# A convolution mixer with a tangent gate, an evenly spread layer norm and a re-ordered tail; inverse norms moved to ScalarE

## What was changed

- The gate is computed as (tanh(g/2) + 1) * a, which is twice a * sigmoid(g). Everything up to the layer norm carries the factor 2: biases are doubled (`bd2`), and the epsilon is four times as large.
- Every inverse norm of 128x512 is exp(-0.5 * ln(v + eps)), two ScalarE operations; the Sqrt and VectorE's reciprocal go.
- The layer norm of half 0 is spread over the slots of GLU 11 to 15, one pair of LN_chunk to a slot.
- Three output groups of half 0 are put between the pieces of the last two convolutions. The last chunk's sums go straight into the statistics matmuls.
- LN_chunk of half 1 comes with every output group from k = 7 on; the MLP's preparation begins earlier, and its statistics of tile 1 are done in the mixer.
- PSUM banks: mixer C begins at the banks that the MLP used longest ago, and uses all 8 of them in the tail.

```diff
+    def rsqrt_act(src, src_res, dst, dst_res, eps=epst):
+        sc.op("act", I("activation", out=dst, in_=src, func=AF.Ln, bias=eps[:, 0:1], scale=1.0),
+              rd=src_res + [const_res], wr=[dst_res])
+        sc.op("act", I("activation", out=dst, in_=dst, func=AF.Exp, scale=-0.5), rd=[], wr=[dst_res])
...
         bres.w = {"E_pe": sc.cnt["E_pe"]}
-        sc.op("act", I("activation", out=dst, in_=bk[:], func=AF.Sqrt, bias=epst[:, 0:1], scale=1.0),
-              rd=[bres, const_res], wr=[dst_res])
-        sc.op("dve", I("reciprocal", out=dst, in_=dst), rd=[], wr=[dst_res])
+        rsqrt_act(bk[:], [bres], dst, dst_res)
...
+            bd2 = sb("c_bd2", (128, KC), F32, ph)
+            sc.op("dve", I("tensor_scalar", out=bd2[:], in0=pv[:, bdcol:bdcol + KC], scalar1=2.0, scalar2=None, op0=ALU.mult),
                   rd=[pv_res], wr=[bsum_res])
+            sc.op("dve", I("tensor_reduce", out=bsum[:], in_=bd2[:], axis=mybir.AxisListType.X, op=ALU.add),
+                  rd=[], wr=[bsum_res])
+            gb = (bank_next[0] + 1) // 4 * 4 % 8
             hbufs = [(hTp, hTp_res), (hTq, hTq_res)]
...
-                i = glu_n[0] % 4
+                i = (gb + glu_n[0] % glu_n[1]) % 8
...
-                    sc.op("act", I("activation", out=si[:], in_=bk[1][0][:], func=AF.Sigmoid),
+                    sc.op("act", I("activation", out=si[:], in_=bk[1][0][:], func=AF.Tanh, scale=0.5),
                           rd=[bk[1][1]], wr=[sir])
-                    sc.op("dve", I("tensor_tensor", out=y[:], in0=bk[0][0][:], in1=si[:], op=ALU.mult),
+                    sc.op("dve", I("scalar_tensor_tensor", out=y[:], in0=si[:], scalar=1.0, in1=bk[0][0][:], op0=ALU.add, op1=ALU.mult),
                           rd=[bk[0][1], sir], wr=[y_res])
...
-                pr, pres = pairs[2 + n % 2], bank_res[4 + 2 * (n % 2):6 + 2 * (n % 2)]
+                pi = (gb // 2 + 2 + n % 2) % 4
+                pr, pres = pairs[pi], bank_res[2 * pi:2 * pi + 2]
...
+            def last_sums(n, t, bs):
+                h, dc = divmod(n, KC)
+                ac, ar = acc_of(n)
+                src = ac[:, t * 512:(t + 1) * 512]
+                for i in range(2):
+                    b, br = next_sq()
+                    q = (rb_persist["k"] - 1) % NSQ
+                    sq_pending.add(q)
+                    if i == 0:
+                        sc.op("act", I("activation", out=b[:], in_=src, func=AF.Copy), rd=[ar[t]], wr=[br])
+                    else:
+                        sc.op("act", I("activation", out=b[:], in_=src, func=AF.Square, bias=bd2[:, dc:dc + 1], scale=1.0),
+                              rd=[ar[t], bsum_res], wr=[br])
+                    bs[i].append((b, br, q))
 
             def LN_stat(t, bs):
                 bk = []
-                for b, br, q in bs[t]:
+                for parts in bs[t]:
                     bk.append(glu_bank())
-                    sq_pending.discard(q)
-                    sc.op("pe", I("matmul", bk[-1][0][:], lhsT=onesm[:], rhs=b[:], start=True, stop=True), rd=[br, const_res], wr=[bk[-1][1]])
+                    for j, (b, br, q) in enumerate(parts):
+                        sq_pending.discard(q)
+                        sc.op("pe", I("matmul", bk[-1][0][:], lhsT=onesm[:], rhs=b[:], start=(j == 0), stop=(j == len(parts) - 1)),
+                              rd=[br, const_res], wr=[bk[-1][1]] if j == 0 else [])
+                    bk[-1][1].w = {"E_pe": sc.cnt["E_pe"]}
                 sc.op("act", I("activation", out=mean[t][:], in_=bk[0][0][:], func=AF.Copy), rd=[bk[0][1]], wr=[mean_res[t]])
                 sq, sqr = next_sg()
                 sc.op("act", I("activation", out=sq[:], in_=bk[0][0][:], func=AF.Square), rd=[bk[0][1]], wr=[sqr])
                 sc.op("dve", I("tensor_tensor", out=rstd[t][:], in0=bk[1][0][:], in1=sq[:], op=ALU.subtract),
                       rd=[bk[1][1], sqr], wr=[rstd_res[t]])
-                sc.op("act", I("activation", out=rstd[t][:], in_=rstd[t][:], func=AF.Sqrt, bias=epst[:, 0:1], scale=1.0),
-                      rd=[const_res], wr=[rstd_res[t]])
-
-            def LN_recip(t):
-                sc.op("dve", I("reciprocal", out=rstd[t][:], in_=rstd[t][:]), wr=[rstd_res[t]])
+                rsqrt_act(rstd[t][:], [], rstd[t][:], rstd_res[t], epst4)
 
             def LN_chunk(h, dc, t, eng="dve"):
                 zb, zr = hbufs[h % 2]
                 ac, ar = acc_of(h * KC + dc)
...
-            ln_of = {12: ((0,), (1,)), 13: ((2,), (3,)), 14: ((4, 5), (6,)), 15: ((7,), ())}
+            slots = {}
+            for k in range(KC):
+                a = 2 * (KC + 3) + 1 + k
+                pair = [(0, 0), (1, 0)] if k == 0 else [(0, 1), (1, 1)] if k == 1 else [(k, 0), (k, 1)]
+                slots[divmod(a, 2)] = pair
             bs = []
             for n in range(N):
                 if n in (1, 4):
@@ -1353,13 +1380,10 @@
                 pieces = conv_pieces(n - 2) if n >= 2 else []
                 todo = [[], []]
                 if n == KC + 3:
-                    todo = [[lambda: LN_stat(0, bs)], [lambda: LN_recip(0), lambda: LN_stat(1, bs)]]
-                if n == KC + 4:
-                    todo[0].append(lambda: LN_recip(1))
-                for i, dcs in enumerate(ln_of.get(n, ())):
-                    for dc in dcs:
-                        for t in range(2):
-                            todo[i].append(lambda dc=dc, t=t: LN_chunk(0, dc, t))
+                    todo = [[lambda: LN_stat(0, bs)], [lambda: LN_stat(1, bs)]]
+                for i in range(2):
+                    for dc, t in slots.get((n, i), ()):
+                        todo[i].append(lambda dc=dc, t=t: LN_chunk(0, dc, t))
...
-            WO_n = [(0, t, dc) for t in range(2) for dc in range(KC)]
-            for n in (N - 2, N - 1):
-                run(conv_pieces(n))
+            pa, pb = conv_pieces(N - 2), conv_pieces(N - 1)
+            run(pa[:2])
+            WO_group(0, 0, 0)
+            run(pa[2:])
+            flush()
+            conv_post(N - 2)
+            WO_group(0, 0, 1)
+            run(pb[:2])
+            WO_group(0, 0, 2)
+            run(pb[2:])
+            flush()
+            conv_post(N - 1)
+            defer.clear()
+            bs = []
+            for t in range(2):
+                b = [[], []]
+                last_sums(N - 1, t, b)
+                for i, p in enumerate(LN_sums(t)):
+                    b[i] = p + b[i]
+                bs.append(b)
+            glu_n[0], glu_n[1] = glu_n[0] % 4, 8
+            late = [lambda dc=dc, t=t: LN_chunk(1, dc, t) for t in range(2) for dc in range(KC)]
+            pre = [lambda dc=dc, t=t: pre_mlp(l, t, dc, "act") for t in range(2) for dc in range(KC)]
+            for k in range(3, 4 * KC):
+                h, r = divmod(k, 2 * KC)
+                t, dc = divmod(r, KC)
                 flush()
-                conv_post(n)
+                WO_group(h, t, dc)
+                if k == 6:
+                    LN_stat(0, bs)
+                if k == 7:
+                    LN_stat(1, bs)
+                if k == 2 * KC + 1:
+                    pre_stat(0)
+                if k == 3 * KC + 4:
+                    pre_stat(1)
+                if k >= 7 and late:
+                    late.pop(0)()
+                if (KC <= k < 2 * KC or k >= 2 * KC + 2) and pre:
+                    pre.pop(0)()
             flush()
-            for j in range(3):
-                WO_group(*WO_n.pop(0))
-            bs = [LN_sums(t) for t in range(2)]
-            for j in range(3):
-                WO_group(*WO_n.pop(0))
-            for t in range(2):
-                LN_stat(t, bs)
-            late = []
-            for t in range(2):
-                late.append(lambda t=t: LN_recip(t))
-                for dc in range(KC):
-                    late.append(lambda dc=dc, t=t: LN_chunk(1, dc, t))
-            while WO_n:
-                flush()
-                late.pop(0)()
-                WO_group(*WO_n.pop(0))
-            for t in range(2):
-                for dc in range(KC):
-                    if t == 1 and dc == 0:
-                        while late:
-                            flush()
-                            late.pop(0)()
-                        flush()
-                    flush()
-                    if late:
-                        late.pop(0)()
-                        flush()
-                    WO_group(1, t, dc)
-                    if t == 1 and dc == 0:
-                        pre_stat(0)
-                    pre_mlp(l, t, dc, "act")
...
-            bank_next[0] = 4
+            bank_next[0] = (gb + glu_n[0] % 8) % 8
...
-            pre=(0, 1), statted={0: (0, 1), 1: (0, 1), 2: (0,)}[kind])
+            pre=(0, 1), statted=(0, 1))
```

More of the change, by code:

```diff
@@ L253, in build_program @@
     epst = sb("epst", (128, 1), F32)
+    epst4 = sb("epst4", (128, 1), F32)
     const_res = Res("const")
@@ L343, in build_program @@
     sc.op("pool", I("memset", epst[:], EPS), wr=[const_res])
```

(29 more changed lines are left out.)

## The program it belongs to

```python
def rmsnorm(x, g):
    return x * lax.rsqrt(jnp.mean(x * x, axis=-1, keepdims=True) + EPS) * g

def mixer_c(h, w_in, w_dw, b_dw, ln_g, ln_b, w_out):
    a, g = jnp.split(h @ w_in, 2, axis=-1)
    y = a * jax.nn.sigmoid(g)
    y = causal_depthwise_conv31(y, w_dw) + b_dw
    y = jax.nn.silu(layernorm(y, ln_g, ln_b))
    return y @ w_out

def channel_mlp(h, w1, w2):
    return jnp.square(jax.nn.relu(h @ w1)) @ w2

for i in range(4):
    x = x + mixer[i % 3](rmsnorm(x, norm_mix[i]))
    x = x + channel_mlp(rmsnorm(x, norm_mlp[i]), m_w1[i], m_w2[i])
return rmsnorm(x, norm_final)
```

## The kernel as it stood

| | |
|---|---|
| time, median of 3 runs | 3348.45 us (3348.12 to 3962.93) |
| the profiled execution | 3348.62 us, span of its slowest core 3347.0 us |
| spans of the 8 cores | 3339.8 to 3347.0 us |
| busy: PE, VectorE, ScalarE, GpSimd | 97%, 65%, 30%, 14% |
| chain that ended last | PE 87%, VectorE 7%, issue 3%, ScalarE 1%, DMA 1% |
| VectorE add of an output to x, 128x512 | x1152, mean 688 ns |
| VectorE reciprocal, 128x512 | x32, mean 3349 ns, 107.2 us in all |
| ScalarE operation with a bias, 128x512, in mixer C | 690 to 720 ns |

### One profiled run, no edit

How to read it: one execution, slowest core, us unless ns; L and a number is a source line. 1 busy time by engine, 2 the same in 40 slices (tenths; PEclk the granted TensorE clock), 3 DMA queues, 4 the chain that set the end, 5 groups by cost and what they waited for, 6 DMA issues and landing times.

```text
span 3347.0 us, 48034 instructions; the slowest of 8 cores (3339.8 to 3347.0 us)
## 1 busy us (share of the span) xinstructions
PE 3240.8 (97%) x16135; PEld 1516.9 (45%) x16135; DVE 2168.4 (65%) x3035; ACT 1002.2 (30%) x1569; POOL 480.9 (14%) x439
## 2 busy tenths in 40 slices
PE   5999999999999999999998999999999999999996
PEld 2454454444444444444564344444454454444442
DVE  5773773765669876666557766566874674656566
ACT  3430440211135521113436511114340351211115
POOL 1120022100012110001334200003020021200003
PEclk9999999999999999999998999999999999999998
DMA  8546646332311553221444222212545544422202
GB/s 181 73 51 88 85 55 76 51 42 35 45 26 26 68 71 46 31 41 18 75 84 75 38 41 36 44 20 35 92 61 72 83 70 57 76 38 40 37 13 101
DMA packets 183165, 192.50 MB, mean 58 GB/s; under 512 B 5264, under 2 KB 153872, under 8 KB 182800
## 3 DMA queue, kind: packets, MB, share of 16 engines
q0 software_dynamic: 165568, 162.03, 35.0%
q1 hardware_dynamic: 17360, 27.40, 2.7%
HBM read 343.04 MB, written 12.58 MB: 106 GB/s over the span
## 4 chain that ended last, share of the span: by engine, by line
PE 87%; DVE 7%; issue 3%; ACT 1%; DMA 1%; POOL 0%; DVEq 0%; SPq 0%; ACTq 0%; POOLq 0%
PE bank L91 87%; DVE xT L91 1%; DVE rsd L91 1%; DMA ring<-toep_b 1%; DVE c_acc L91 1%; DVE a_stats L91 1%; DVE a_vu L91 1%; DVE bank L91 1%; DVE hTp L91 1%; DVE m_hT L91 0%; ACT L91 0%; DVE b_t L91 0%; DVE a_mv L91 0%; DMA ring<-a_b_in 0%; ACT b_pooled L91 0%
## 5 line engine op out<-in xcount | busy, mean ns | idle before, releaser
L91 DVE TENSOR_TENSOR xT<-bank,xT 128x512 f32<-128x512 f32 x1152 | 785.3, 688 | 368.7 <-PE bank L91 364.3
L91 PE MATMUL bank<-hTp,ring 128*128 128x512 bf16 x4224 | 944.1, 380 | 7.0 <-DVE xT L91 6.2
L91 PE MATMUL bank<-m_aT,ring 128*128 128x512 bf16 x4096 | 908.8, 379 | 5.8 <-DVE xT L91 4.4
L91 ACT ACTIVATE m_aT<-m_rl 128x512 bf16<-128x512 f32 x512 | 320.4, 629 | 1270.2 <-DVE m_rl L91 1257.8
L91 PEld LDWEIGHTS bank<-hTp,ring 128*128 128x128 bf16 x4224 | 408.5, 98 | 485.7 <-issue 14.3
L91 PEld LDWEIGHTS bank<-m_aT,ring 128*128 128x128 bf16 x4096 | 400.5, 98 | 492.4 <-issue 13.8
L91 PE MATMUL bank<-m_hT,ring 128*128 128x512 bf16 x2048 | 452.5, 379 | 0.0
L91 PE MATMUL bank<-ring,hTp 128*128 128x512 bf16 x1536 | 340.5, 384 | 19.0 <-DVE hTp L91 19.0
L91 DVE SCALAR_TENSOR_TENSOR m_rl<-bank,rsd 128x512 f32<-128x512 f32 x256 | 175.5, 690 | 244.2 <-PE bank L91 191.9
L91 PE MATMUL bank<-a_vu,ring 128*128 128x512 bf16 x1536 | 333.5, 379 | 0.0
L91 DVE SCALAR_TENSOR_TENSOR m_rl<-bank,m_rstd 128x512 f32<-128x512 f32 x256 | 174.8, 689 | 233.8 <-PE bank L91 175.9
(11 more groups left out here) (103 smaller groups left out, 1881.3 us busy)
## 6 DMA issues: line engine op xcount, KB each, us to landing
ring<-m_w POOLq DMA_DIRECT2D x64, 1024.0 KB, 10.5
ring<-a_w_in POOLq DMA_DIRECT2D x48, 1024.0 KB, 11.0
ring<-a_w_out POOLq DMA_DIRECT2D x32, 768.0 KB, 9.6
xT<-x SPq DMA_DIRECT2D x16, 512.0 KB, 18.9
ring<-toep_b SPq DMA_DIRECT2D x128, 64.0 KB, 2.4
ring<-c_w_in POOLq DMA_DIRECT2D x8, 1024.0 KB, 10.6
out<-xT SPq DMA_DIRECT2D x16, 512.0 KB, 2.8
toep_b<-c_toep POOLq DMA_DIRECT2D x1, 4096.0 KB, 53.0
```

What stands on the lines that cost most here:

```text
L91: return lambda e: getattr(e, _method)(*args, **kwargs)
```

## Timing with the edit

Change in run time: -0.41%.

| | before | after |
|---|---|---|
| median of the timed executions | 3407.28 us (3348.12 to 3962.93, 7 runs) | 3337.23 us (3335.19 to 3953.63, 7 runs) |
| profiled execution, span of its slowest core | 3347.0 us | 3334.8 us |
| spans of the 8 cores | 3339.8 to 3347.0 us | 3325.0 to 3334.8 us |
| mean granted clock of the cores | 0.986 to 0.989 | 0.982 to 0.985 |
| PE busy, VectorE busy | 3240.8, 2168.4 us | 3260.6, 2052.9 us |

The ratio of after to before is 0.9959, 95% interval 0.9942 to 0.9976: 14 us faster, within 2%. The medians of 7 contain executions that were disturbed on one die, four of the seven of before among them; the ratio leaves them out, and so does all that follows. The sign was right and the time lies in the range, but the 26 us that were forecast are twice what came.

A forecast was written before the change was run, and what follows sets the result against it. PE, 97% busy, was taken as the bound. Gains of 14 us at mixer C's end, 6 before it, 2 at entry and next MLP, and 4 from other reciprocals sum to 26 us: 3322 us, 3308 to 3338 in 8 cases of 10.

The forecast's parts named there:

- the 26 us that were forecast: Whole kernel: the sum of the forecast gains, 14, 6, 2 and 4 us, for a time of 3322 us.
- PE is the bound, only its gaps and low clock can be won: Whole kernel: PE is 97% busy, so only its gaps and half-clock stretches can be won, most at mixer C's end.
- the term of 4 us for the reciprocals at the start, at the layer borders and ahead of the last stores: Outside mixer C: reciprocals of 3.35 us become 0.7 us and perhaps a table load, winning 4 us.
- Mixer C was to bring 22 us: Mixer C: 14 us at its end, 6 us before that, 2 us at entry and the next MLP's first matmuls.
- Entry and first half: Entry to mixer C, priced together with the first matmuls of the next MLP: 2 us won.
- the rest: Mixer C from 1745 us: 6 us won up to 1790 us, then 14 of 30 us at its end.
- The fill of the first gap: Mixer C's end, from 1790 us: three output groups fill PE's gap, busy 4.43 of 10 us; part of 14 us won.
- 9 us of waits for normalised chunks: Mixer C's end: 9 us of PE's waits for normalised chunks remain, part of the 16 of 30 us that stay.
- Tanh and Silu in one set, Ln and Exp in one set: ScalarE in mixer C: the forecast's gain supposed shared tables; the rival put each pair in different tables, giving 3355 us.
- 3355 us: Rival, GLU 11 to 15: separate tables make ScalarE hold the gates back, PE's clock falls; no chance of its own given.
- some 16 were forecast: Mixer C before its end: if Tanh and Silu share a table, some 16 of 25 table loads go; within 6 us.
- the range of 3308 to 3338 us: Whole kernel: the time lies within 3308 to 3338 us in 8 cases of 10, around 3322 us.

## Looking back

### Why the forecast of 26 us was half wrong

The main cause of the outcome is a lower granted clock in the first 240 us, which the changed kernel's own faster first norms bring on and which costs it about 20 us. By the runs: with mixer C changed and all RMS norms as before, the kernel took 3340 to 3345 us, 9 less than before; with the RMS norms made fast too, all but the first two, it took 3315 to 3319 us, 26 less again; with the first two fast as well, which is the whole change, 3335 to 3338 us, 20 more. On core 7 the changed program saves 37.9 us behind the start, but the start, where 7.9 us were won at first, ends 16.4 us behind. After the change the clock of PE is 0.81 for about 161 us from the first norms on, in 22 of 28 pairs of cores; PE then did 229 matmuls in 60 us instead of 278, and one pair is enough to set the time. With the first two norms of the program put back to Sqrt and VectorE's reciprocal, and nothing else changed, the kernel took 3315 to 3319 us in all its executions but one (3341), instead of 3337. With Ln and Exp kept and the results held back by a spare 3.35 us operation on VectorE it took 3315 to 3318 us. With only these two norms made faster in the old kernel it took 3372 to 3378 us, 0.7% longer than before (1.0052 to 1.0092). So the faster instructions do no harm; the earlier start of the work behind them does. That it is PE's work in particular is argued: VectorE's moved with it in every run. That the low clock is an accident of the chip or of another part of the change is ruled out by this.

Point by point:

- "PE is the bound, only its gaps and low clock can be won" held. The forecast looked for low clock only where the trace of before showed it, and took the clock elsewhere as given. This is the step that failed: the term of 4 us for the reciprocals at the start, at the layer borders and ahead of the last stores, which put the clock behind the start at nothing. It priced the start by the duration of the instructions taken away. The wait did shrink as it should (19.0 to 12.1 us for the first tiles, 7.9 us won by matmul 100), and then 24.3 us were lost by matmul 900 on core 7.
- The same term was too small everywhere else: by the runs above the RMS norms beside the first two brought 26 us. On core 7 the stretch from matmul 900 to the entry of mixer C gained 4.1 us, that behind mixer C 3.5 us, the final norms 7.2 and what lies behind the last matmul 3.3 us: 18.1 in all, and part of what mixer C gained comes beside it. What shrank most is PE's wait for VectorE's additions to x, over the whole span 17.3 us before, 13.4 with mixer C changed and the old RMS norms, 1.7 after. The forecast had the 17.3 us before it and priced the reciprocals without them. In the last 35 us three reciprocals of 3.35 us lay on VectorE one after the other among the last additions to x, and 10.5 us went with them up to the end of the span, more than the last one alone was worth (from matmul 16100 to the last 23.0 us, then 15.8; still 23.9 with mixer C changed and the old RMS norms).
- Mixer C was to bring 22 us, and this was too much. It brought 19.8 on core 7, but 7.1 of them are less waiting for the DMA of the banded weights (8.8 us before, 1.7 after), which most cores don't share: the six cores with all their records gained 9 to 21 us, 15 on average. Entry and first half brought 5.5 us on core 7 where 2 were given, and from a loss of 1.6 to a gain of 7.3 on the other five; the rest brought 14.3 on core 7 and 11 to 13 on the others where 20 were given. The fill of the first gap worked for the most part (PE busy 8.09 and 9.20 of 10 us at this place of the program, not 4.43), and 9 us of waits for normalised chunks were forecast in the tail and 10.7 measured for those of the second half (8.3 before).
- With all RMS norms in the old way and mixer C changed, the kernel took 3340 to 3345 us, ratio 0.9972: 9 us, not the 20 that the traces of core 7 had led to expect before this run. Core 7 gained 16.7 us, of which 7.7 are its wait for banded weights (8.8 us before, 1.1 here); the slowest core still waits 8.5 us for them, as the slowest did before. A gain read from one core is partly this wait.
- Tanh and Silu in one set, Ln and Exp in one set: held, so ScalarE did not hold the gates back, which would have led to 3355 us. ScalarE went from 25.33 to 14.88 us of 30 in the stretch before the tail, and 25 table loads became 14, 11 fewer where some 16 were forecast.
- That the time stayed inside the range of 3308 to 3338 us is luck: the errors had opposite signs. On core 7 the fast RMS norms outside mixer C, the first waits among them, won 26.0 us where 4 were given; mixer C, its wait for banded weights apart, brought some 9 us less than the 22 forecast; and 24.3 us of low clock were left out. With the low clock gone and the first two norms as before, the kernel took some 3317 us, 5 less than forecast.

What stays open is what exactly in the work of the start sets the low clock off. With the second norm alone held back it came in 0 of 14 pairs, with the first alone held back in 9 of 32, with none held back in 22 of 28. Both waits thus seem to take part, and the second more, though these are 4, 10 and 8 executions only. But in the profiled execution after the change four cores fell at 37 us, ahead of the second wait, and the run with the same first wait and the second held back never did so. The profiled executions of all eight kernels show what goes with it: behind the second wait PE's clock was at 0.50 for 10.2 us on 37 cores, of which none fell, and for 3.4 or 6.8 us on 27 cores, of which 14 fell (four of them at 37 us already, behind a first stretch of 6.8 us). A half-clock stretch of at most 6.8 us thus went ahead of every fall seen, but 13 cores had one behind the second wait and did not fall. Nor was it tried whether a pair of cores alone, or cores started apart, would fall.

### What to carry to other kernels

When a change makes the start of a program faster, compare the granted clock of the first 300 us of every core, not only the waits: a wait of 10 us may be what keeps all cores at full clock behind it, and one deliberate delay of 3.35 us (the second norm's) was worth more than 20 us here. A busy share of 1.00 hides this; the number of matmuls in equal stretches shows it. Price an instruction on the chain once for each time that it stands there in a row, above all behind the last matmul, and take a stage's gain from the slowest core, not from the best, and look how much of it is a DMA wait that differs from core to core (here 3.0 to 8.8 us before the change).

### What was not expected of the hardware

- A third value of the granted clock, 0.81, between 0.50 and 1.00. It began 4 to 6 us after the clock had come back from 0.50 to 1.00, lasted 160 to 162 us on every profiled core that had it (with the short half-clock stretches taken as part of it), and then ended while PE went on as densely as before. The Trainium skill, "TensorE: Matmul & The Clock Gate", section "Seeing it yourself", tells of a limiter at 13/16 of the clock, which takes the whole die once three of its cores run dense matmuls and stays while the load lasts. The value agrees (13/16 is 0.8125). The rest does not in the profiled executions: all 8 cores ran dense matmuls for nearly all of 3.3 ms at 1.00, it took pairs of cores and not dies (in one execution after the change cores 0 and 1 alone had the lower mean clock, 0.983), and it let go after about 161 us under full load.
- The kernel before is not free of it: 1 of 102 pairs was some 15 us longer at 0.979, and so was that execution (3361.74 us instead of 3348); there is no trace of it, so that it is the same event is likely and not shown. A rare event became the usual one by 7 us of waiting less.
- The time then has two values, not a spread: with the first norm alone held back, executions lay at 3313 to 3316 us or at 3335 to 3339 us, and nothing between.
